# Seven weight pairs in the experts' ring, an early pair, whole-block transposes and reordered first loads in a two-layer trunk

## What was changed

- The first input block is computed before the tail. Its first unit's loads and splits are cut in pieces; the tail's weights come in one load afterwards, into a place of their own. TensorE runs six matmuls on zeros before the first data, and ScalarE does a copy ahead of the first cast.
- The experts' ring has seven pairs (fourteen units). The seventh lies in space that is no longer given to Pool's DMA descriptors (2,048 bytes are left to them) and in that of two other buffers. The early pair is now the fourth pair of the stage, in the space of the sums' buffers. It and the spare pair are loaded when the last transposes ahead of the output projection are done; the first eight pairs have an order of transfer of their own.
- Gate and up rows are turned by four 128x128 transposes where there were eight 64x64 products.
- The first layer's loop over expert quads is unrolled, as the second's was.

The core of the diff:

```diff
-SB_IN0, SB_OUT0 = 0, 9
+SB_TAIL, SB_OUT0 = 1, 9
...
+FIRST_PIECES = ([slice(NB * c, NB * (c + 1)) for c in range(4)], [slice(2 * NB * c, 2 * NB * (c + 1)) for c in range(2)])
...
+RING_PAIRS = (6, 2, 5, 3, 0, 4, 1)
+SPARE_PAIR = 6
+N_PAIRS, EARLY_PAIR = 6 * NEXP, 3
+FIRST_PAIRS = (0, 3, 5, 7, 1, 6, 2, 4)
+
+
+def turn_of(n):
+
+    return divmod(n - (n > EARLY_PAIR), len(RING_PAIRS))
+
+
+def pair_of(n):
+
+    return RING_PAIRS[turn_of(n)[1]]
+
+
+def pairs_in(p):
+
+    return [n for n in range(N_PAIRS) if n != EARLY_PAIR and pair_of(n) == p]
...
-        w_all = sb("w_all", [P, 12, 4 * NB], offset=0)
+        spare_at = at[0]
+        at[0] += 2 * 16 * NB
+        w_all = sb("w_all", [P, 14, 4 * NB], offset=0)
+        ws = sb("ws", [P, GROUPS, P], offset=spare_at)
+        squares = sb("squares", [P, 2, RANK], offset=spare_at)
...
-        early = sb("early", [P, 2, 4 * NB], offset=o3[0] - 4 * 2 * 4 * NB)
+        logitsT = sb("logitsT", [P, SEQ], offset=rt_at)
+        place_f = sb("place_f", [P, TT, 2, CAP], offset=rt_at + 16 * SEQ)
+        early = sb("early", [P, 2, 4 * NB], offset=b_at)
...
-            if layer == 0:
-                with eng.Fori(1, NQUAD - 1) as q:
-                    body(q, False, False)
-            else:
-                for q in range(1, NQUAD - 1):
-                    body(q, False, False)
+            for q in range(1, NQUAD - 1):
+                body(q, False, False)
...
+            def number(self, q, pos):
+                return (PER_QUAD * q + self.index(q, pos)) // 2
 
             def landed(self, q, pos):
 
-                if self.is_early(q, pos):
-                    return early_in, 16 * (1 if self.sb0 == SB_MOE0 else 2)
-                s, turns = self.slot(q, pos), self.in_ring(q, pos) // 12
-                before = LANDED[self.sb0 + s // 4] - (1 if s >= 10 and self.sb0 == SB_MOE1 else 0)
-                return landed[s // 4][s % 4], 16 * 4 * q + 16 * (before + turns + 1)
-
-            def pair_freed(self, q, pos):
-                return self.freed(q, pos + 1)
-
-            def freed(self, q, pos):
-
-                i = self.index(q, pos)
-                if isinstance(q, int) and q == 0 and i < 12:
-                    s = self.slot(q, pos)
-                    return 4 * freed_by(self.sb0 + s // 4) + s % 4 + 1
-                if isinstance(q, int) and q == 0 and i < 26:
-                    return 4 * self.sb0 + i - 14 + 1
-                return PER_QUAD * q + (4 * self.sb0 + i - 12 + 1)
+                n = self.number(q, pos)
+                if n == EARLY_PAIR:
+                    return early_in, 16 * (self.layer + 1)
+                p = pair_of(n)
+                return pair_in[p], 16 * (self.layer * len(pairs_in(p)) + turn_of(n)[0] + 1)
+
+            def freed(self, n):
+
+                p = pair_of(n)
+                if turn_of(n)[0]:
+                    before = pairs_in(p)[turn_of(n)[0] - 1]
+                    return 4 * self.sb0 + 2 * before + 2
+                last = self.sb0 - (2 if p < 2 else 1)
+                return 4 * last + (2 * p + 1) % 4 + 1
...
-                load(0, j, A["ev_w_in_tail"][j], n=TAIL)
-            for j in range(4):
-                load(1, j, unit(w_in0, 0, j))
+                if j == 0:
+                    for c, done in ((0, first_in), (2, landed[1][0])):
+                        sp.dma_start(w_land[:, 4, c * NB:(c + 2) * NB], unit(w_in0, 0, 0)[:, c * NB:(c + 2) * NB]) \
+                            .then_inc(done, 16)
+                else:
+                    load(1, j, unit(w_in0, 0, j))
+            sp.dma_start(tail_land[:], A["ev_w_in_tail"]).then_inc(tail_in, 16)
...
+                    def first_pairs():
+
+                        sp.wait_ge(t_filled, (T_OUT0, T_OUT1)[layer] - T_OUT0 + 8)
+                        for n in FIRST_PAIRS:
+                            e, j = divmod(n, 4)
+                            if n == EARLY_PAIR:
+                                sp.dma_start(early[:].rearrange("p u n -> p (u n)"), moe_src(layer, e, 0, j)) \
+                                    .then_inc(early_in, 16)
+                            elif pair_of(n) == SPARE_PAIR:
+                                sp.dma_start(w_all[:, 2 * SPARE_PAIR:2 * SPARE_PAIR + 2, :].rearrange("p u n -> p (u n)"),
+                                             moe_src(layer, e, 0, j)).then_inc(pair_in[SPARE_PAIR], 16)
+                            else:
+                                fetch(12 * e + 2 * j, e, 0, j)
+
+                    if first:
+                        first_pairs()
...
+            def blank(n):
+
+                for _ in range(n):
+                    pe.matmul(bank[7][:, 0:2 * P], X[:, 0, 0:P], X[:, 0, P:3 * P], start=True, stop=True)
+
+            pe.wait_ge(blank_set, 1)
+            blank(4)
+            pe.wait_ge(xT_in[0], 16)
+            blank(1)
+            pe.wait_ge(first_in, 16)
+            blank(1)
             for j in range(4):
-                pe.wait_ge(t_low, 2 * j + 2)
-                wait_low(pe, 0, j)
+                if j:
+                    pe.wait_ge(t_low, 2 * j + 2)
+                for c in range(4):
+                    if j == 0 and c in (0, 2):
+                        pe.wait_ge(t_low, c // 2 + 1)
+                    if j == 0 and c < 3:
+                        pe.wait_ge(first_low, c + 1)
+                    elif j == 1 and c == 0:
+                        pe.wait_ge(first_low, 4)
+                    elif c == (3, 2, 0, 0)[j]:
+                        wait_low(pe, 0, j)
+                    t = 4 * j + c
+                    for a in range(TT):
+                        ins = three(bank[2 + a][:], xT_hi[:, t, a * P:(a + 1) * P], xT_lo[:, t, a * P:(a + 1) * P],
+                                    hi(j)[:, c, :], lo(j, 1)[:, c, :], t == 0, t == KT - 1)
+                ins.then_inc(used, 1)
+            for j in range(4):
+                wait_low(pe, SB_TAIL, j)
+                w_high, w_low = (w[:, j, :].rearrange("p (c n) -> p c n", c=4) for w in (tail_hi, tail_lo))
                 for c in range(4):
                     t = 4 * j + c
-                    ins = three(bank[0][0:TAIL, 0:SEQ], hi(j, TAIL)[:, c, :], lo(j, 0, TAIL)[:, c, :], xT_hi[:, t, :],
-                                xT_lo[:, t, :], t == 0, t == KT - 1)
+                    ins = three(bank[4][0:TAIL, 0:SEQ], w_high[:, c, :], w_low[:, c, :], xT_hi[:, t, :], xT_lo[:, t, :],
+                                t == 0, t == KT - 1)
...
                         for c in range(4):
-                            for h in range(2):
-                                ins = pe.matmul(bank[6 + h][:, c * CAP:(c + 1) * CAP], gu_s[halves[h], c * P:(c + 1) * P],
-                                                const[halves[h], halves[h]], start=True, stop=True)
+                            ins = pe.transpose(bank[6][:, c * P:(c + 1) * P], gu_s[:, c * P:(c + 1) * P], ident)
                         if is_wide(layer, q, e):
                             for c in range(4):
-                                ins = pe.matmul(bank[6][:, (4 + c) * CAP:(5 + c) * CAP], gu_x[:, c * P:(c + 1) * P],
...
+            act.wait_ge(blank_set, 1)
+            act.copy(spare[0], X[:, 0, 0:1])
             for j in range(4):
                 act.wait_ge(xT_in[j], 16)
-                act.copy(xT_hi[:, 4 * j:4 * j + 4, :], x0T[:, 4 * j:4 * j + 4, :]).then_inc(t_high, 2)
-                split(0, n=TAIL, js=[j])
+                if j == 0:
+                    for t in (0, 2):
+                        act.copy(xT_hi[:, t:t + 2, :], x0T[:, t:t + 2, :]).then_inc(t_high, 1)
+                else:
+                    act.copy(xT_hi[:, 4 * j:4 * j + 4, :], x0T[:, 4 * j:4 * j + 4, :]).then_inc(t_high, 2)
+                if j >= 2:
+                    split(0, js=[j])
+                for m, v in enumerate(FIRST_PIECES[j] if j < 2 else ()):
+                    if j == 0 and m == 0:
+                        act.wait_ge(first_in, 16)
+                    elif (j, m) in ((0, 2), (1, 0)):
+                        act.wait_ge(landed[1][j], 16)
+                    act.copy(w_hi[:, j, v], w_land[:, 4 + j, v]) \
+                        .then_inc(hi_done if m + 1 == len(FIRST_PIECES[j]) else first_high, 1)
...
+            dve.memset(X[:, 0, 0:3 * P], 0.0).then_inc(blank_set, 1)
...
-    nc = bacc.Bacc("TRN2", target_bir_lowering=False, num_devices=1)
+    nc = bacc.Bacc("TRN2", target_bir_lowering=False, num_devices=1, dynamic_dma_scratch_size=2048)
```

More of the change, by code:

```diff
@@ L101, in ring @@
 def ring():
-    seen, group, before = [0, 0, 0], [], []
+    seen, group, before = [0, 0], [], []
     for sb in range(SB_END):
+        if sb == SB_TAIL or SB_MOE0 <= sb < SB_IN1 or sb >= SB_MOE1:
+            group.append(None)
+            before.append(0)
+            continue
         if sb < SB_OUT0:
[L107 to L111, removed]
+            g = 1 if sb == 0 else sb % 2
         else:
@@ L122 @@
 GROUP, LANDED = ring()
-def landed_before(sb, j):
```

(157 more changed lines are left out.)

3 lines of the change are left out of this document (removed).

## The program it belongs to

```python
for i in range(DEPTH):                       # DEPTH = 2
    j = i // 2
    if i % 2 == 0:
        h = x @ ev_w_in[j]
        c_q, c_kv, k_r, g_q, g_k, g_v, g_lr, g_o = jnp.split(h, EVEN_SPLITS, axis=-1)
        o_a = mla(c_q, c_kv, k_r, ...)
        o_b = gla(g_q, g_k, g_v, g_lr, g_o, ...)
        mix = jnp.concatenate([o_a, o_b], axis=-1) @ ev_w_out[j]
    else:
        h = jax.nn.gelu(x @ od_w_in[j])
        mix = spatial_gating(h, ...) @ od_w_out[j]
    x = layer_norm(ALPHA * x + mix, ln_mix_g[i], ln_mix_b[i])
    ffn = grouped_moe(x, router_w, router_b, moe_w_gate[i], moe_w_up[i], moe_w_down[i])
    x = layer_norm(ALPHA * x + ffn, ln_ffn_g[i], ln_ffn_b[i])

def grouped_moe(...):
    ...                                      # combine: weights of each token's two experts
    for e in range(N_EXPERTS):               # 16
        h = jax.nn.silu(t @ w_gate[e]) * (t @ w_up[e])
        y = y + combine[:, e:e + 1] * (h @ w_down[e])
```

## The kernel as it stood

| | |
|---|---|
| median of 3 runs | 1627.89 us (1626.01 to 1630.12) |
| the profiled execution's own time | 1631.01 us |
| its span in the profile | 1629.1 us |
| TensorE matmul busy | 1554.6 us (95%) |
| VectorE, ScalarE busy | 701.7 us (43%), 455.7 us (28%) |
| moved by DMA | 527.45 MB, mean 324 GB/s |
| chain that ended last | TensorE 77%, DMA 18%, VectorE 3%, ScalarE 1% |

### Its profile

How to read it: one execution, slowest core, us unless ns; L and a number is a source line. 1 busy time by engine, 2 the same in 40 slices (tenths; PEclk the granted TensorE clock), 3 DMA queues, 4 the chain that set the end, 5 groups by cost and what they waited for, 6 DMA issues and landing times.

```text
span 1629.1 us, 19539 instructions
## 1 busy us (share of the span) xinstructions
PE 1554.6 (95%) x8002; PEld 917.6 (56%) x8002; DVE 701.7 (43%) x1004; ACT 455.7 (28%) x594; POOL 9.5 (1%) x19
## 2 busy tenths in 40 slices
PE   7999999999999999899889999999999999999994
PEld 6888887885353343343348888887434335344332
DVE  5444577635333332333247474463444233233325
ACT  5334466424020111011035453342311102111102
POOL 0010000000000000000000000000000000000000
PEclk9999999999999999999999999999999999999998
DMA  9565243558999999999997555446999999999996
GB/s 351 191 199 223 91 143 150 192 193 334 413 428 428 427 427 429 428 428 428 423 399 286 193 197 181 155 155 239 369 414 426 430 425 391 417 427 427 428 422 241
DMA packets 51174, 527.45 MB, mean 324 GB/s; under 512 B 5612, under 2 KB 6188, under 8 KB 12691
## 3 DMA queue, kind: packets, MB, share of 16 engines
q1 hardware_dynamic: 49874, 522.27, 78.7%
q0 software_dynamic: 1216, 4.02, 0.8%
HBM read 524.17 MB, written 2.10 MB: 323 GB/s over the span
## 4 chain that ended last, share of the span: by engine, by line
PE 77%; DMA 18%; DVE 3%; ACT 1%; SPq 1%; issue 0%; DVEq 0%; ACTq 0%
PE bank L1289 27%; DMA w_all<-in_moe_w_down 18%; PE bank L821 10%; PE bank L823 10%; PE bank L822 10%; PE bank L1247 4%; PE bank L1359 2%; PE bank L1341 1%; PE bank L1449 1%; PE bank L1260 1%; DMA w_land<-in_ev_w_in 1%; PE bank L833 1%; PE bank L1031 0%; PE bank L1033 0%; PE bank L1032 0%
## 5 line engine op out<-in xcount | busy, mean ns | idle before, releaser
L1289 PE MATMUL bank<-w_all,xg 128*64 128x512 f32 x2016 | 449.8, 596 | 16.8 <-DMA w_all<-in_moe_w_gate_up 15.9
L1289 PEld LDWEIGHTS bank<-w_all,xg 128*64 128x64 f32 x2016 | 138.3, 137 | 294.7 <-issue 258.7
L821 PE MATMUL bank<-w_hi,T_hi 128*128 128x512 f32 x736 | 291.0, 395 | 3.5 <-DVE w_lo L2096 2.6
L2096 DVE TENSOR_TENSOR w_lo<-w_land,w_hi 128x2048 fp32r<-128x2048 f32 (+1 forms) x96 | 211.9, 2216 | 182.6 <-ACT w_hi L1649 182.5
L823 PE MATMUL bank<-w_hi,T_lo 128*128 128x512 f32 x736 | 287.7, 391 | 0.0
L822 PE MATMUL bank<-w_lo,T_hi 128*128 128x512 f32 x736 | 287.4, 391 | 0.0
L1649 ACT CAST w_hi<-w_land 128x2048 fp32r<-128x2048 f32 (+1 forms) x100 | 184.0, 1852 | 222.7 <-PE bank L823 219.5
L2643 DVE TENSOR_TENSOR y_lo<-bank,y_hi 128x512 fp32r<-128x512 f32 x54 | 37.4, 692 | 430.6 <-ACT y_hi L1895 430.6
L2654 DVE SCALAR_TENSOR_TENSOR X<-bank,weight,X 128x512 f32<-128x512 f32 x224 | 152.4, 743 | 48.8 <-PE bank L1359 48.8
L821 PEld LDWEIGHTS bank<-w_hi,T_hi 128*128 128x128 f32 x736 | 138.7, 188 | 34.9 <-DVE w_lo L2096 3.4
L823 PEld LDWEIGHTS bank<-w_hi,T_lo 128*128 128x128 f32 x736 | 138.6, 188 | 29.0
(11 more groups left out here) (359 smaller groups left out, 1336.1 us busy)
## 6 DMA issues: line engine op xcount, KB each, us to landing
w_all<-in_moe_w_gate_up SPq DMA_DIRECT2D x124, 2048.0 KB, 17.5
w_all<-in_moe_w_down SPq DMA_DIRECT2D x56, 2048.0 KB, 20.7
w_land<-in_ev_w_in SPq DMA_DIRECT2D x32, 1024.0 KB, 4.9
w_land<-in_od_w_in SPq DMA_DIRECT2D x32, 1024.0 KB, 4.9
w_land<-in_ev_w_out SPq DMA_DIRECT2D x16, 1024.0 KB, 4.8
w_land<-in_od_w_out SPq DMA_DIRECT2D x16, 1024.0 KB, 4.8
w_all<-in_moe_w_down SPq DMA_DIRECT2D x12, 1024.0 KB, 24.3
w_land<-in_att_w SPq DMA_DIRECT2D x7, 1024.0 KB, 4.8
```

What stands on the lines that cost most here:

```text
L821: pe.matmul(dst, hi_l, hi_r, start=start, stop=False)
L1289: ins = pe.matmul(dst[halves[h], :], cols(c), U.weights(q, pos + h)[:, c, :], start=start and c == 0, stop=stop and c == 3)
L2096: dve.tensor_tensor(w_lo[:, 4 * h + j, w], w_land[:, 4 * h + j, w], w_hi[:, j, w], ALU.subtract) \
```

## Timing with the edit

Faster: a run takes 1.0% less time than it did.

The kernel after takes 1611.18 us (median of 4 runs, 1610.94 to 1612.92), the kernel before, run beside it, 1629.01 us (1626.01 to 1631.02). The ratio is 0.9896, with a 95% interval of 0.9883 to 0.991: 17.8 us less by the medians, about 1%. The two profiled executions have spans of 1611.1 and 1629.1 us; the one after is the slowest of its four runs (1612.92 us).

What follows compares the result with a forecast made beforehand. It took weight transfers to bound both expert stages and TensorE the dense stage. Start 5.5, ring 6 + 6 and turns 1 sum to 18.5 us, giving 1609.5 us; range 1601 to 1618, 8 times in 10.

Steps and rivals of the forecast that it cites:

- the start: Start of the kernel: less waiting, less low clock and an earlier beginning save 5.5 us, handed on by the TensorE-bound dense stage.
- the ring in each stage: Both expert stages: one more pair keeps the weight stream further ahead, saving 6 us in the first and 6 in the second.
- the turns: Turning gate and up rows: four whole-block transposes may save 0.1 to 0.2 us each, worth only 1 us where TensorE limits.
- the weight stream sets the end of both expert stages: Both expert stages: weight transfers set the end though TensorE is busy nearly throughout; TensorE waits 15.9 + 12.4 us for weights.
- three parts (2.6, 1.6 and 1.5 us): Start of the kernel: second wait removed 2.6 us, low clock about 1.6 us, beginning some 1.5 us earlier; counted as 5.5.
- The ring in the first stage: First expert stage: stream one pair further on when TensorE starts, 4.9 us, plus about 1 from less blocking; counted as 6.
- less blocking: First expert stage, after TensorE starts: less blocking of the transfers adds about 1 us to the pair's 4.9.
- The ring in the second stage: Second expert stage: same lead as the first plus part of the wide-expert pause, but less waiting to lose; 6 us.
- the pause: Second expert stage: transfers pause around the wide expert, 403 GB/s at 0.97 share; 3% of 80 us is 2.4, partly gained.
- Pool's smaller descriptor space: Attention or gating: Pool's table loads arrive in pieces, some 30 us late, ending near 1640 us; slower overall given 0.04.

## Afterwards

### Why the prediction was right, and which terms were off

The main cause of the gain is the seventh pair in the experts' ring: with the ring cut to six pairs alone the kernel took 1626.65 us, for 1611.18 with seven, a difference of 15.5 us. With the turns (of gate and up rows) put back to eight small products as well, the same cut went from 1615.94 to 1626.14 us, 10.2 us. The whole gain is 17.8 us, or 16.8 against the kernel before that ran beside these runs. The forecast of 1609.5 us took off four terms, 18.5 us in all: 5.5 for the start, 6 for the ring in each stage, 1 for the turns. The ring's 12 us lie between the 10.2 and 15.5 measured. The start, with the rest of the change, brought some 2 us instead of 5.5; the turns brought more than 1 with seven pairs. That the total came within 1.7 us is therefore in part luck: misses went both ways.

- **That the weight stream sets the end of both expert stages: right.** The stream runs at 428 GB/s through the middle of both, before and after. With the turns alone put back TensorE had 10 us more work in each stage, and the stages grew by 1.4 and 2.5 us; its waits for weights in the second stage shrank from 10.2 to 2.9 us instead. The second stage is then close to both limits: TensorE was busy 450.3 of its 454.4 us.
- **The start, 5.5 us "which the dense stage hands on": the size was right, the handing on was not.** Its three parts (2.6, 1.6 and 1.5 us) add up to 5.7. Early in the attention the kernel after leads by 5.46 us (a transpose begins at 191.15 us for 196.61). One later product ran at a lower granted clock and took 5.41 us for 3.72, so 3.8 us reached the first stage. With six pairs and the old turns, all that is left of the change gave 1.9 us by the medians (1626.14 us for 1628.01), and the interval of that ratio (0.9984 to 1.0003) includes no gain. There the first stage was 1.4 us longer than in the kernel before (459.8 for 458.3); why is open.
- **The ring in the first stage, 4.9 us for one more pair and 1 for less blocking: the first part right, the second not seen.** Six pairs for seven cost 4.6 us there, and 4.4 with the old turns.
- **The ring in the second stage, 6 us: somewhat too small.** The forecast counted the same lead of 4.9 us and only part of the pause that the stream makes at the wide expert (the one with 96 tokens), because this stage "has less waiting to lose". With six pairs for seven the stage was 8.8 us longer with the new turns and 6.2 with the old. In each comparison one first gather ran at a lower clock (1.2 and 1.4 us, to opposite sides); without it they come to 7.7 and 7.6 us. The term that was mis-sized is the pause, put at 2.4 us as 3% of 80: a full stream shows a share of 1.01 and 428 GB/s, so the 403 GB/s of the kernel before are 4.7 us of rest in those 80. With six pairs the stream went at 369 and 410 GB/s around the wide expert, 3.6 us of rest, with seven at 428 and 426. The pair's 4.9 and this pause make 8.5 us; the 0.8 to 0.9 us above the measured 7.7 and 7.6 are not explained. There was waiting enough to lose: TensorE waited 9.5 us for weights in this stage of the kernel before, and the seventh pair took the waits from 9.1 to 2.9 us with the old turns and from 16.3 to 10.2 with the new.
- **The turns, 0.1 to 0.2 us each and 1 us in all: too small.** A turn became 0.63 us shorter (0.41 for 1.04 us), which is 10 us of TensorE's time in each stage. By the medians that is worth 4.8 us with seven pairs (1615.94 for 1611.18 us) and nothing with six (1626.14 for 1626.65 us, 0.5 the other way). The stages of the profiled executions, without the gathers at another clock, give 1.4 and 1.1 us with seven pairs and 1.1 and 1.0 with six. The granted clock of the executions bears on the difference: its mean was 0.9932 with seven pairs and new turns and 0.9915 with the old ones, but 0.9915 and 0.9933 with six. At some 1 us for 0.001 (the last section) that is an estimated 1.8 us in favour of the new turns with seven pairs and 1.9 against them with six, which leaves 2.9 and 1.4 us; the ring's 15.5 and 10.2 us become 13.6 and 12.1 in the same way. So it is not shown that the turns need the seventh pair; why the clock differs between these programs is open.
- **Pool's smaller descriptor space, the way to the other side: did not come.** Queue 0 carries the same 1216 packets and 4.02 MB before and after, Pool is busy 9.5 us in both, and no wait of TensorE for a table appears among its waits. In the Trainium skill, the page SBUF — State Buffer, section SBUF size: 192, 224, or 256?, takes 16 KiB a partition away for descriptors. No run here shows that figure; the kernel after was built with 2,048 bytes for them, and the space that this freed went to the weights.

The early transfer of the fourth pair gave no gain that shows by itself: with six pairs and the early pair in its new place the first stage took 458.6 us with the new turns and 459.8 with the old, for 458.3 before. The unrolled loop was not tried by itself.

In the Trainium skill, Perfetto Trace Analysis, section Optimization Strategy, gaps that repeat on the engine that should be saturated are a sign that there may not be enough SBUF or PSUM for the next tile. This case agrees: one more pair of buffers took TensorE's repeated waits of up to 1.3 us for weights in the second stage from 9.1 to 2.9 us with the old turns. The stream had a gap too, once in that stage: 369 GB/s at the wide expert with six pairs, 428 with seven.

### What to carry to other kernels

Where a stream of weights sets the end of a stage, ask what the stream has done when the stage begins and where it stops inside it: here another pair of buffers was worth about its bytes over the rate (4.9 us) once, and most of the stop that it bridged (3.6 us). Time saved on an engine that waits for the stream comes back for the most part as waiting; here 10 us in each stage turned into 1.1 to 1.4. So where an engine's own work became shorter too, a wait list that does not shrink is no evidence that nothing was won: TensorE's waits for expert weights grew by 4.6 us (28.3 to 32.9) while the kernel became 17.8 us faster. Read the stage's length between two fixed places.

### What the runs showed of the hardware

The granted clock fell for a stretch at different places in executions of nearly the same program, and each fall cost 1.2 to 1.7 us. The second stage's first gather took 4.24 and 4.22 us in two profiled executions and 5.58, 5.59 and 5.40 in three, with the two short ones under different rings and turns. The product in the attention took 5.41 us in three of the four profiles with the new start, where the wait of 0.58 us ahead of it was the same as in the kernel before with its 3.72 us; in the fourth, with six pairs, it took 3.72 us, and the clock was 0.83 earlier, from 195 to 205 us. Four profiles with the new start have such a fall in the attention and the one before has none; whether the start causes it was not tried. Differences of one or two microseconds between two single profiles are therefore not yet differences between kernels.

The same is seen without profiles. Of the 19 executions of the kernel before that ran beside the experiments, the five with a mean granted clock of 0.991 or 0.992 took 1627.73 to 1630.89 us, the seven with 0.994 or 0.995 took 1624.51 to 1627.58. A line through the 47 executions of the five kernels, each taken about its own mean, falls by 1.05 us for 0.001 of mean granted clock; this is an estimate, as the record gives the clock to 0.001 only.
